# Output products of two attention heads issued in turn, in a two-block network of one kernel

## The edit

Output products are no longer issued behind the scores of head h+2 for each head. They are issued once for each pair of heads, behind the odd head's transposes and the scores of the head two further on, and alternate between the even and the odd head at each key tile. The semaphore for a finished output bank is raised once by 2 instead of twice by 1.

```diff
-        def outputs(h):
-            p, a = p0 + 1, (h % 2) * HD
-            if h % 2 == 0:
-
-                pe.e.wait_ge(evac[p % 2], p // 2 + max(0, h - 2))
-
-            b = att_bank(n, h, 3)
-            pe.e.wait_ge(bank_free[b % 4], b // 4 + 1)
-            o = out_half(n, h // 2)
+        def outputs(heads):
+            p = p0 + 1
+            pe.e.wait_ge(evac[p % 2], p // 2 + max(0, heads[0] - 2))
+
+            for h in heads:
+                b = att_bank(n, h, 3)
+                pe.e.wait_ge(bank_free[b % 4], b // 4 + 1)
+            o = out_half(n, heads[0] // 2)
             for kt in range(NT):
-                ins = nc.tensor.matmul(o[a:a + HD, kt * P:SEQ], v[:, kt, h * HD:h * HD + HD],
-                                       pt[:, h % 2, TRI_AT[kt]:TRI_AT[kt] + SEQ - kt * P],
-                                       start=kt == 0, stop=kt == NT - 1)
-            ins.then_inc(w["out"], 1)
+                for h in heads:
+                    a = (h % 2) * HD
+                    ins = nc.tensor.matmul(o[a:a + HD, kt * P:SEQ], v[:, kt, h * HD:h * HD + HD],
+                                           pt[:, h % 2, TRI_AT[kt]:TRI_AT[kt] + SEQ - kt * P],
+                                           start=kt == 0, stop=kt == NT - 1)
+            ins.then_inc(w["out"], 2)
@@
             turned(h)
             if h + 2 < HEADS:
                 scores(h + 2)
-            outputs(h)
+            if h % 2:
+                outputs((h - 1, h))
```

## What the kernel has to compute

```python
# first: position bias, softmax over the keys up to the query
scores = einsum('bclhd,bcshd->bchls', q, k_band) * HEAD_DIM ** -0.5 + bias
p = softmax(where(valid, scores, -1e30))
o = einsum('bchls,bcshd->bclhd', p, v_band)
# second
s = einsum('bqhd,bkhd->bhqk', qi, k) * scale + ci.transpose(0, 2, 1)[..., None] - ck[:, :, None, :]
pr = softmax(where(kpos <= pi, s, NEG_INF))
return einsum('bhqk,bkhd->bqhd', pr, v)
```

## The kernel as it stood

| what | value |
|---|---|
| time, median of three runs | 2789.88 us |
| span of the profiled execution | 2789.7 us (that execution's time is its span) |
| TensorE matmuls busy | 2515.7 us, 90% of the span |
| VectorE busy | 1800.4 us, 65% |
| ScalarE busy | 964.0 us, 35% |
| GpSimd busy | 1468.6 us, 53% |
| output products, line 1368 | 128 instructions, from 210.4 to 1651.0 us |
| first attention | head 0's transposes start at 203.50 us; first matmul of the projection behind it at 281.46 us |
| second attention | head 1's transposes start at 1591.43 us; first matmul of the projection behind it at 1654.86 us |
| end of the first attention | products of head 6 at 270.22 us for 4.28 us, transposes of head 7 at 274.43 us, products of head 7 at 276.60 us for 2.37 us |
| end of the second attention | products of head 6 at 1642.77 us for 4.08 us, transposes of head 7 at 1646.78 us, products of head 7 at 1648.95 us for 2.37 us |

### One profiled run, no edit

One profiled execution on the slowest core, in us unless ns is written; L12 is line 12 of the kernel. 1 busy time (PEld: TensorE's weight loads), 2 busy tenths in 40 slices (PEclk: granted clock), 3 DMA queues, 4 the chain that ended last, 5 costly groups with the idle time before them and its releaser, 6 DMA issues.

```text
span 2789.7 us, 36720 instructions
## 1 busy us (share of the span) xinstructions
PE 2515.7 (90%) x12718; PEld 1994.1 (71%) x12718; DVE 1800.4 (65%) x2200; ACT 964.0 (35%) x1494; POOL 1468.6 (53%) x1234
## 2 busy tenths in 40 slices
PE   4968989968999999899687889999996789999998
PEld 2754767856777778678476558888885678888887
DVE  6669866757676766667678766666136954666324
ACT  2013257733444432577422323222014632222102
POOL 4730333436454443344355216676778937666775
PEclk8977989989999999899888789999998999999999
DMA  8735579952323322699532113333232123333222
GB/s 314 253 128 206 187 252 328 320 177 77 98 83 98 96 77 98 239 335 320 183 80 80 64 53 93 103 90 102 91 109 61 39 54 94 103 91 105 87 94 83
DMA packets 319122, 386.73 MB, mean 139 GB/s; under 512 B 51578, under 2 KB 259214, under 8 KB 318902
## 3 DMA queue, kind: packets, MB, share of 16 engines
q1 hardware_dynamic: 261424, 335.84, 36.8%
q10 hardware_dynamic: 34438, 28.08, 3.3%
q0 software_dynamic: 23168, 21.59, 2.3%
HBM read 397.62 MB, written 55.41 MB: 162 GB/s over the span
## 4 chain that ended last, share of the span: by engine, by line
PE 36%; POOL 19%; issue 17%; DVE 14%; DMA 10%; ACT 2%; SPq 0%; ACTq 0%; POOLq 0%; DVEq 0%
POOL WL L837 14%; PE PAIR L529 6%; PE PAIR L530 5%; PE PAIR L531 5%; POOL WH L833 5%; PE PAIR L1842 4%; DMA RAW<-in_ffn_w_up 3%; PE BANK L529 2%; PE BANK L530 2%; PE BANK L531 2%; PE BANK L2287 2%; DMA RAW<-in_moe_w 2%; PE PAIR L1812 2%; DMA ADA_A<-in_ada_w 2%; DVE ADA_SUM L634 1%
## 5 line engine op out<-in xcount | busy, mean ns | idle before, releaser
L837 POOL TENSOR_TENSOR WL<-RAW,WH 128x512 fp32r<-128x512 f32 x584 | 817.6, 1430 | 12.2
L529 PE MATMUL PAIR<-HH,WH 128*128 128x512 f32 x1792 | 710.6, 397 | 57.2 <-POOL HL L1126 30.8
L530 PE MATMUL PAIR<-HL,WH 128*128 128x512 f32 x1792 | 701.0, 391 | 0.0
L531 PE MATMUL PAIR<-HH,WL 128*128 128x512 f32 x1792 | 700.5, 391 | 0.0
L832 POOL TENSOR_TENSOR TURN<-ONES 128x1 f32<-128x1 f32 x146 | 34.7, 238 | 914.3 <-PE PAIR L531 837.3
L529 PEld LDWEIGHTS PAIR<-HH,WH 128*128 128x128 f32 x1792 | 338.5, 189 | 141.8 <-issue 44.6
L531 PEld LDWEIGHTS PAIR<-HH,WL 128*128 128x128 f32 x1792 | 338.4, 189 | 71.4
L530 PEld LDWEIGHTS PAIR<-HL,WH 128*128 128x128 f32 x1792 | 338.8, 189 | 70.9 <-issue 2.4
L833 POOL TENSOR_SCALAR WH<-RAW 128x2048 fp32r<-128x2048 f32 x146 | 281.0, 1925 | 0.0
L2022 POOL DMA_INDIRECT XG<-htok_scratch,GATHER_I x78 | 106.0, 1359 | 259.0 <-PE PAIR L1812 153.0
L529 PE MATMUL BANK<-WH,GH 128*128 128x256 f32 x624 | 181.0, 290 | 0.0
(11 more groups left out here) (530 smaller groups left out, 4878.2 us busy)
## 6 DMA issues: line engine op xcount, KB each, us to landing
RAW<-in_moe_w SPq DMA_DIRECT2D x156, 512.0 KB, 6.9
RAW<-in_ffn_w_up SPq DMA_DIRECT2D x88, 512.0 KB
W2RAW<-in_moe_w SPq DMA_DIRECT2D x78, 512.0 KB, 6.1
ADA_B<-in_ada_w SPq DMA_DIRECT2D x30, 1024.0 KB, 5.4
RAW<-in_ssm_w_in SPq DMA_DIRECT2D x48, 512.0 KB
ADA_A<-in_ada_w SPq DMA_DIRECT2D x18, 1024.0 KB, 7.3
RAW<-in_ffn_w_down SPq DMA_DIRECT2D x32, 512.0 KB
RAW<-in_ev_w_in SPq DMA_DIRECT2D x20, 512.0 KB
```

The source lines that it names most:

```text
L529: nc.tensor.matmul(o, wh, xh, start=start, stop=False)
L530: nc.tensor.matmul(o, wh, xl, start=False, stop=False)
L531: return nc.tensor.matmul(o, wl, xh, start=False, stop=stop)
L837: ins = pool.tensor_tensor(WL[:, s, c], RAW[:, s, c], WH[:, s, c].bitcast(F32), ALU.subtract)
```

## Measured

About level: a run takes 0.31% more time than it did.

The changed kernel takes 2799.35 us (median of 8 runs, 2795.95 to 2802.72), the kernel before 2789.95 us beside it (8 runs). The ratio is 1.0031 with a 95% interval of 1.0021 to 1.0040: about 9 us slower, small but clear of the noise. Ratios here go by all runs and not by the two medians. The profiled execution has a span of 2797.8 us against 2789.7, 8.1 us more.

What follows compares the result with a forecast made beforehand. The prediction took VectorE to set the pace in the attentions, with output products off the path. +2 us in six pairs and +2 us at the two ends were summed as about +3 us, giving 2793 us, range 2783 to 2803.

Steps and rivals of the forecast that it cites:

- the output products lie off the path, and VectorE sets the pace: In the attentions VectorE was said to set the pace; output products fill TensorE while VectorE works, off the critical path.
- TensorE runs every even head at half clock: At even heads, TensorE's transposes and next scores were taken to run at half clock, 1.97 and 4.58 us on the path.
- products in turn would take half: A pair's alternating products overlap: about 2.4 us instead of 4.7 at full clock, 4.5 instead of 9.1 at half.
- some 28 us of TensorE time freed: Shorter products in eight pairs free some 28 us of TensorE time, nearly none of it on the path.
- the clock would rise later, so that odd heads run slow: Behind an even head's scores TensorE idles some 4 us, so the clock rises later and odd heads run slow.
- products and adaLN columns: Behind a slow odd head's transposes and scores, these delay the next even head by 0 to 2.7 us.
- a faster even head nearly cancels this, for +2 us in six pairs: Next even head at full clock wins back about 2.3 of 4.58 us; net 0 to +1 a pair, +2 in six.
- the ends cost +2 us: At each attention's end, products come last and the projection starts slow: 0 to +3 us each, +2 likely together.

## Review

### Why the prediction was right in most of its mechanism and too small in its sum

The main cause of the 9 us: moving the even heads' products away left TensorE idle for about 4 us behind each even head's scores. The clock then rose later, and odd heads that had run at full clock began at half: heads 1, 3 and 5 of the first attention, heads 1 and 5 of the second. Their slow transposes, scores and products held up the next even head. The number that shows it without any reordering: with only the even heads' products taken out of the kernel before, the time rose from 2790.29 to 2798.8 us, nearly as far as with the change. And with those products issued a second time in their old place, which fills the gap, the changed kernel came down from 2799.35 to 2794.1 us.

**That the output products lie off the path, and VectorE sets the pace: right for the first attention before.** There TensorE stood idle for 2.1 to 2.5 us ahead of heads 2, 4 and 6 until VectorE had their probabilities ready, so the TensorE time saved was worth nothing by itself. The forecast also took it that TensorE runs every even head at half clock. That held in the first attention only. In the second, head 2's transposes took 1.07 us and the scores behind heads 2 and 4 ran at full clock.

**That products in turn would take half: right.** The two heads' 16 instructions took 2.37 us at full clock and 4.53 at half, to the digit what the 8 of one head took before. The Trainium skill, "TensorEngine Tiling (Array Packing)", section "Performance Considerations", names a left operand with a free dimension of 64 as a case for two column tiles; the trace agrees, with 2.37 us for 16 and for 8. In series, in the same place, the kernel took 2807.03 us. The forecast of some 28 us of TensorE time freed was too high: the products took 51 us in all before and 33 after, because seven of the eight pairs ran at half clock for all or most of their time.

**That the clock would rise later, so that odd heads run slow: right for five of the six odd heads with a gap ahead of them.** Head 3 of the second attention was slow before as well. In the first attention odd heads 3 and 5 had 0.96 and 0.98 of the clock before and 0.57 and 0.55 after. The Trainium skill, "TensorE: Matmul & The Clock Gate", section "Why this matters for your kernels", advises against idle gaps between bursts of matmuls; the trace agrees for heads 1, 3 and 5 of both attentions, which came behind gaps of 3.9 to 4.7 us and all began at half clock. The length of the gap alone does not decide it here. Head 7 of the second attention came behind 3.89 us of idle time and ran its transposes at full clock (1.06 us), and before the change head 3 of that attention came behind only 2.42 us and ran them at half (1.94 us).

**That products and adaLN columns (16 instructions of one column each that TensorE issues behind an odd head's products, in the first attention only) would delay the next even head by 0 to 2.7 us: slightly short in the first attention.** VectorE had head 2's probabilities ready 2.7 us before TensorE took up their transposes. From an odd head's transposes to the next even head's took 13.4, 13.0 and 13.4 us in the first attention, against 10.1, 10.3 and 10.5 before: 2.7 to 3.3 us more. Over both attentions these six stretches grew by 12.3 us, 2.05 us each, since the one from head 3 to head 4 of the second became 2.7 us shorter.

**That a faster even head nearly cancels this, for +2 us in six pairs: the step that failed.** From head 0 to head 6 the two attentions cost 8.0 us (68.49 less 63.69, and 63.99 less 60.77). The 12.3 us above were lost, and the stretches from an even head to the next odd one gave back only 4.3, where the forecast reckoned with about 2.3 us at each of six even heads. The win came in full once: from head 2 to head 3 of the first attention the time fell by 3.4 us, because the even head there ran at 1.07 and 2.42 us. Elsewhere it failed for three reasons. Heads 6 have no scores of a later head behind them, so a full clock had no 4.6 us to halve: from head 5 to head 6 the change lost 2.9 and 2.6 us, 5.5 of the 8.0. In the second attention heads 2 and 4 had run their scores at full clock before, so there was nothing to win: head 2 to head 3 took 8.99 us before and after, head 4 to head 5 8.68 and 8.99. And in the first attention head 4 began at full clock but its scores took 4.46 us instead of 2.42, so that only 0.7 us came back. The first reason can be read from the order of the program. The second could be read from the trace before, of which the forecast had taken one head of one attention for all. The third is the clock of one execution.

**That the ends cost +2 us: right in size (+1.2), not shown in cause.** Head 6 to the projection became 1.3 us shorter in both together, and the projection's slow start behind the second attention cost 2.5, in the one execution that was profiled. But with the old order put back for heads 6 and 7 the kernel took 2799.75 us, no less, and its projection began slow as well. So the cause of this term stays open.

The forecast was 2793 us. Its two terms, +2 and +2, make +4 where its sum says about +3; the slip of 1 us does not matter beside the 8.0 us measured for the first term. The chance of slower was set at 0.35, below that of no difference at 0.45. That 2799.35 lies inside the range of 2783 to 2803 is owed to the width of the range and not to the sum. What stays open is how the 1.1 us outside the attentions and the slow start come about, and whether the last 3.8 us between the kernel with the gap filled and the one before are real: the interval of that ratio, 0.9996 to 1.0019, does not say.

### What to carry to other kernels

Work of TensorE that is off the critical path may still pay for the clock of the work that is on it: before moving or shrinking it, look at what else would keep TensorE busy there, and which stage would then run slow. Where the slow clock merely changes places between two kinds of stage, set off gain against loss stage by stage and read the clock of each stage from the trace: one that has nothing long to run, or that ran at full clock already, cannot give the loss back. Two matmuls with 64-column operands that write the two halves of the partitions cost the time of one here when issued in turn, which is worth having where TensorE is the limit.

### What the runs showed of the hardware

Matmuls that write different column groups overlap, as this kernel's 32-column ones did before the change. The runs add that fp32 products with 64 columns, each of them two instructions and with a weight load of its own, overlap without any loss: 16 of two heads took 2.37 us, as long as 8 of one head.

Less work made the kernel slower and superfluous work made it faster: 64 instructions taken out of the kernel before cost 8.5 us, and 64 added to the changed kernel brought back some 5.

The busy time of TensorE is no measure of its work, since a lower clock stretches it. Between heads 1 and 2 of the first attention the changed kernel shows 51 instructions in 13.40 busy us at a clock of 0.56 (its window stands above), the kernel before 42 in 7.79 us at 0.93:

```profile
214.30:224.30 10.00, 7.79 (x42) 5.17 (x42) 9.72 (x19) 3.47 (x13) 0.00 (x0) 0.93 0.61 212
```
